# Encoder block on 8 cores: fewer, larger DMAs, inverse denominators by Ln and Exp, the attention mask as a product, weighted sums two steps behind the scores

## The chip, the cores and the metric

The kernel runs on the eight cores of one Trainium2 chip. Each core computes one of the eight sequences of the batch, and the cores exchange nothing. The time is the device time in microseconds of the slowest core. Of the kernel before, three runs are given, and one more execution was profiled.

## The reference, cut to what matters

One sequence is 2048 tokens by 1024 channels. The block has an attention branch, a convolution branch, a gated merge and a feed-forward part.

```python
h = rmsnorm(x, norm1_w); proj = h @ w_in            # q, k, v, conv_in, gate_logits
q = partial_rope(rmsnorm(q)); k = partial_rope(rmsnorm(k))   # 3 groups x 8 heads x 64, 16 of 64 rotated
for g, (window, dilation) in enumerate(((128, 1), (512, 4), (2048, 16))):
    o_g, lse_g = dilated_window_attention(q[g], k[g], v[g], dilation, 64)  # |distance| <= 64
attn = sum(softmax(lse over g)[g] * o_g)            # = sum of numerators / sum of denominators
y_a = attn @ w_o_attn
u = a * sigmoid(b); u = depthwise_conv(u, width 31); u = silu(layernorm(u)); y_b = u @ w_pw_conv
x = x + (g_a * y_a + g_b * y_b) @ w_out             # g = sigmoid(gate_logits + b_gate)
x = x + (silu(gt) * up) @ w_ffn_out                 # gt, up = rmsnorm(x) @ w_ffn_in
```

## The kernel before

Each of the five engines has its program written out by hand, in program order, with semaphores between them. There is no scheduler: an instruction that waits holds everything behind it on its engine. All activations are kept transposed (channels on the 128 partitions, tokens along the row).

**Projections.** For each of the three groups, PE makes q and k in 32 units of 8 matmuls (L360), ACT squares them and makes Ln and Exp of the mean (L630, L636, L639), and DVE scales and writes them as bf16 to `qT` and `kT` (L821, semaphore `s_qn`).

**Rotation.** Two head pairs of q and of k are a half `hi` (six in all, two for each group). The 16 rotated rows of each head are collected in the tiles `rx` and `ry` by 32 DMAs of 8 partitions on SP's queue (L285, L286), turned by DVE (`turn`, L809: the product with the cosine) and POOL (L980, L983: the product with the sine, and the sum), and put back by 16 DMAs (L293, `s_scat`). The next half is collected only after that. DVE turns the first half of a group among the scalings of the projection, and the second half in the first four steps of the attention.

**Attention.** 80 steps (32, 32 and 16 for the groups). In step n PE computes the values of a key block (L375), puts the mask (0 or -30000) in PSUM by a product with the identity (L390, two matmuls of 512 columns), and adds the scores (L407). ACT copies the values (L649, `s_vt`) and makes the exponentials of the 1024 scores (L654, `s_p`) into one of three buffers `pT`. PE then makes the weighted sums (L425) and the sums with ones, which are the denominators (L431), of step n-1. These lie in three PSUM banks, 4 to 6. When a query block has all of its keys, DVE drains its bank into `AD` (`add_up`: L835 a copy in group 0, L837 a sum in the others, `s_acc`), and PE waits for that before it opens the bank again. By the table of steps, in group 0 from its third step on, step n opens the bank that was closed in step n-1. In group 1 every second step does so, and in group 2 each step's second half does.

**Convolution.** PE makes a and b in 16 units (L455, L458) in two buffers each, ACT the sigmoid (L661), DVE the product (L860) and the matrices of the taps (L851). Ahead of the first four units' products DVE makes the reciprocals of a quarter of the denominators each (L857), and POOL multiplies (L1015). 64 DMAs (L299) carry the product into `U`, the layout of the convolution. After the convolution (L473) come the statistics (L478, L479, fed by POOL's casts L1028), the layer norm on DVE and POOL (L871, L875, L1034), Silu on ACT (L682), and 64 DMAs (L305) into `ucT`. ACT waits for all of these before it makes the gates of the first merge block (L692).

**Merge and feed-forward** follow (from L486 on) and are not touched by the change but for their first gates.

## Time and profile before

| | us |
|---|---|
| median of three runs (lowest, highest) | 1458.93 (1458.12, 1460.49) |
| profiled execution, its time | 1458.28 |
| its span, slowest core (core 5) | 1456.6 |
| PE busy, share of the span | 1219.5, 84% |
| DVE / ACT / POOL busy | 559.0 / 498.0 / 233.8 |
| the chain that ended last | PE 65%, SPq 11%, issue 6%, DVE 5%, ACT 5%, DMA 5%, POOL 4% |

PE is TensorE, DVE is VectorE, ACT is ScalarE, POOL is GpSimd, and SPq is the queue on which SP issues DMAs. A busy time says how long an engine worked, not whether anyone waited for it. In the table of 40 slices of 36.4 us, PE is at nine tenths or more in every slice from the 22nd on, and in 8 of the 21 before.

### The profile page before, as it was taken

To read this page: it belongs to the slowest core of one execution; us is meant where nothing else is said; L and a number is where in the kernel's file an instruction comes from. 1 tells how busy PE (TensorE), PEld (TensorE's weight loads), DVE (VectorE), ACT (ScalarE), POOL (GpSimd) and SP (SyncE) were. 2 spreads that over 40 slices of the span, in tenths; PEclk is the share of its full clock that TensorE was granted. 3 is DMA by queue.
4 is the path that set the end of the run, shared out by engine and by line. 5 is a ranking of instruction groups with operands and counts; after the bars stand their busy time and mean duration, and the time that the engine had idled before them with its cause. 6 is when DMAs were issued, how large, how long until landed. Compare 5 with 4: busy or idle time off the path is not lost.

```text
span 1456.6 us, 20296 instructions; the slowest of 8 cores (1449.1 to 1456.6 us)
## 1 busy us (share of the span) xinstructions
PE 1219.5 (84%) x7208; PEld 588.9 (40%) x7208; DVE 559.0 (38%) x633; ACT 498.0 (34%) x739; POOL 233.8 (16%) x237
## 2 busy tenths in 40 slices
PE   3596799939998574495609999999999999999999
PEld 0143464426644451142304444444444444444444
DVE  4742333524433549950522224345123321233124
ACT  3595367815596231023522232333110011100110
POOL 0111400322003402401413212211000010001000
PEclk9998799969999787797859999999999999999999
DMA  9512402114111220017322301031521052100417
GB/s 283 81 29 35 81 4 45 25 34 74 31 30 26 38 55 0 10 37 128 70 72 91 59 0 58 1 87 25 84 38 29 1 88 44 30 15 7 81 46 199
DMA packets 40960, 79.02 MB, mean 54 GB/s; under 512 B 6816, under 2 KB 12960, under 8 KB 39328
## 3 DMA queue, kind: packets, MB, share of 16 engines
q0 software_dynamic: 19888, 37.53, 15.9%
q1 hardware_dynamic: 20976, 40.20, 10.3%
q8 instruction: 61, 1.00, 0.3%
q14 instruction: 35, 0.29, 0.1%
HBM read 93.22 MB, written 8.39 MB: 70 GB/s over the span
## 4 chain that ended last, share of the span: by engine, by line
PE 65%; SPq 11%; issue 6%; DVE 5%; ACT 5%; DMA 5%; POOL 4%; ACTq 0%; DVEq 0%; POOLq 0%
PE ps_all L597 10%; PE ps_all L582 10%; PE ps_all L579 10%; PE ps_all L375 5%; PE ps_all L494 4%; PE ps_all L545 3%; PE ps_all L486 3%; PE ps_all L360 3%; SPq L293 3%; SPq L285 3%; SPq L305 2%; DMA arena<-arena 2%; SPq L286 2%; DMA arena<-xT 2%; PE ps_all L390 2%
## 5 line engine op out<-in xcount | busy, mean ns | idle before, releaser
L360 PE MATMUL ps_all<-arena 128*128 128x512 bf16 x768 | 186.0, 386 | 14.2 <-DVE arena L790 13.4
L748 ACT ACTIVATE arena<-ps_all 128x512 f32<-128x512 f32 x88 | 52.6, 597 | 358.0 <-PE ps_all L579 358.0
L579 PE MATMUL ps_all<-arena 128*128 128x512 bf16 x704 | 166.8, 380 | 2.3 <-DVE arena L944 2.3
L582 PE MATMUL ps_all<-arena 128*128 128x512 bf16 x704 | 167.6, 381 | 0.0
L597 PE MATMUL ps_all<-arena 128*128 128x512 bf16 x704 | 152.4, 379 | 0.0
L944 DVE TENSOR_TENSOR arena<-ps_all,arena 128x512 bf16<-128x512 f32 x88 | 60.8, 692 | 238.4 <-PE ps_all L582 237.1
L360 PEld LDWEIGHTS ps_all<-arena 128*128 128x128 bf16 x768 | 75.1, 99 | 111.5 <-issue 26.5
L821 DVE SCALAR_TENSOR_TENSOR arena<-ps_all,vecs_sb,arena 128x512 bf16<-128x512 f32 x96 | 71.8, 750 | 103.1 <-ACT arena L639 102.7
L375 PE MATMUL ps_all<-arena 128*128 128x256 bf16 (+1 forms) x848 | 106.9, 289 | 0.0
L579 PEld LDWEIGHTS ps_all<-arena 128*128 128x128 bf16 x704 | 68.9, 98 | 85.6 <-issue 2.8
L582 PEld LDWEIGHTS ps_all<-arena 128*128 128x128 bf16 x704 | 69.2, 98 | 84.4 <-issue 2.2
L597 PEld LDWEIGHTS ps_all<-arena 128*128 128x128 bf16 x704 | 68.9, 98 | 83.0
L486 PE MATMUL ps_all<-arena 128*128 128x512 bf16 x256 | 62.1, 387 | 47.7 <-DVE arena L881 46.7
L654 ACT ACTIVATE arena<-ps_all 128x1024 bf16<-128x1024 f32 x80 | 82.0, 1024 | 51.6 <-PE ps_all L407 51.4
L956 DVE TENSOR_TENSOR arena<-ps_all,arena 128x512 f32<-128x512 f32 x96 | 66.4, 692 | 85.3 <-PE ps_all L597 85.3
L837 DVE TENSOR_TENSOR arena<-ps_all,arena 128x512 f32<-128x512 f32 x64 | 67.3, 1089 | 61.9 <-PE ps_all L431 61.8
L963 POOL DMA_DIRECT2D arena<-w_fi x44 | 23.4, 539 | 388.7 <-PE ps_all L582 375.0
L375 PEld LDWEIGHTS ps_all<-arena 128*128 128x128 bf16 (+1 forms) x848 | 80.5, 125 | 12.8 <-issue 2.0
L980 POOL TENSOR_TENSOR arena<-arena 128x512 f32<-128x512 bf16 x24 | 41.2, 1716 | 262.6 <-DMA arena<-arena 260.1
L425 PE MATMUL ps_all<-arena 128*64 128x128 bf16 x640 | 35.2, 231 | 55.8 <-DVE arena L837 35.6
L649 ACT ACTIVATE arena<-ps_all 128x256 bf16<-128x256 f32 (+1 forms) x80 | 34.2, 427 | 119.5 <-PE ps_all L375 116.3
L1041 POOL TENSOR_TENSOR arena<-arena 128x512 bf16<-128x512 f32 x32 | 45.0, 1406 | 179.4 <-DVE arena L889 179.4
(108 smaller groups left out, 1480.6 us busy)
## 6 DMA issues: line engine op xcount, KB each, us to landing
arena<-arena SPq DMA_DIRECT2D x416, 32.0 KB, 1.9
arena<-w_fi POOLq DMA_DIRECT2D x44, 256.0 KB, 4.6
arena<-xT SPq DMA_DIRECT2D x8, 1024.0 KB, 23.4
arena<-w_in_c POOLq DMA_DIRECT2D x32, 256.0 KB, 10.0
outT<-arena SPq DMA_DIRECT2D x32, 256.0 KB, 3.2
arena<-xT SPq DMA_DIRECT2D x3, 2048.0 KB, 13.0
arena<-w_fo POOLq DMA_DIRECT2D x22, 256.0 KB, 11.4
arena<-w_in_c POOLq DMA_DIRECT2D x2, 2048.0 KB, 16.3
```

Source lines behind the costliest of these rows:

```text
L360: mm = e.matmul(psb[i % 4], lhsT=wsl[:, j, kc, :], rhs=hT[:, kc, tk(tb)], start=(kc == 0), stop=(kc == 7))
L375: mm = e.matmul(psb[7][m0:m0 + nk, 256 * vi:256 * vi + 256], lhsT=keys, rhs=wv_view[:, kc, 256 * half:256 * half + 256], start=(kc == 0), ...
L486: mm = e.matmul(psb[p], lhsT=wga[:, c, kc, :], rhs=hT[:, kc, tk(tb)], start=(kc == 0), stop=(kc == 7))
L494: mm = e.matmul(psb[p], lhsT=wgb[:, c, kc, :], rhs=hT[:, kc, tk(tb)], start=(kc == 0), stop=(kc == 7))
L579: mm = e.matmul(GT, lhsT=wff[:, sg, kc, :], rhs=hT[:, kc, tk(tb)], start=(kc == 0), stop=(kc == 7))
L582: mm = e.matmul(UP, lhsT=wff[:, sg + 1, kc, :], rhs=hT[:, kc, tk(tb)], start=(kc == 0), stop=(kc == 7))
L597: mm = e.matmul(psb[4 + v % 4], lhsT=bv(A_W + fi * 512, 1024)[:, c * 128:(c + 1) * 128], rhs=aT[:, fi, tk(tb)], start=(fi == 0), stop=(fi ...
L654: e.activation(out=pT[:, n % 3, :, :, :], in_=ps_all[:, 1024 * (n % 2):1024 * (n % 2) + 1024].rearrange("p (h a t) -> p h a t", h=2, a=2), ...
L821: e.scalar_tensor_tensor(out=T.rearrange("p (r m) -> p r m", r=d)[:, :, tb * w:(tb + 1) * w], in0=residues(psb[k % 4], d), scalar=vecs[:, ...
L837: e.tensor_tensor(out=tile, in0=num, in1=tile, op=ALU.add).then_inc(s_acc, 1)
L944: e.tensor_tensor(out=aT[:, fi, tk(tb)], in0=psb[2 * (u % 2) + 1], in1=sg_t[:, u % 2, :], op=ALU.mult).then_inc(s_a, 1)
L956: e.tensor_tensor(out=x1(c, tb), in0=psb[4 + v % 4], in1=x1(c, tb), op=ALU.add).then_inc(s_res, 1)
```

## The change

**DMAs.** The rows of each head are permuted on the host, so that the 32 rotated rows of a head pair lie together (partitions 48 to 79). A half is then collected by 10 DMAs and put back by 2. The chunk order is now q, q, k, k, and one wait stands ahead of the five DMAs of q and one ahead of those of k. The channels of the convolution are permuted too, and `U` and `ucT` are filled by 16 DMAs each.

**Mask.** It is now 1 or 0. The two identity matmuls of each step go, and DVE multiplies `pT` by the mask in place (`s_mk`), 1024 bf16 elements.

**Order.** PE runs the weighted sums of step n-2 behind the scores of step n. DVE masks step n first and then drains step n-2.

**Denominators.** ACT makes Ln and then Exp with scale -1, on 1024 elements at a time: six of the 16 instructions behind the last steps of group 2, ten after it. DVE's reciprocals go.

**Convolution and layer norm.** The units of the convolution's input take four buffers each (all eight banks), so that PE waits for the last drain before the first unit. The layer norm's subtractions are shared between DVE (10 of 16 tiles, both operations) and POOL (6 of 16). ACT makes the first eight gates before it waits for `ucT`.

```diff
-CHUNKS = [[0, 4, 1, 5], [2, 6, 3, 7]]
+CHUNKS = [[0, 1, 4, 5], [2, 3, 6, 7]]
...
-                for hh in range(2):
-                    for part in range(2):
-                        row, src = 16 * ci + 8 * hh, 64 * hh + 8 * part
-                        e.dma_start(out=rx[64 * part + row:64 * part + row + 8, :], in_=T[src:src + 8, j % 4, :]).then_inc(s_gat, 16)
...
+            for qk, T in ((0, qT), (1, kT)):
+                e.wait_ge(s_qn, 16 * hi + 8 * (qk + 1))
+                if qk == 0 and hi > 0:
+                    e.wait_ge(s_scat, 32 * hi)
+                r0 = 64 * qk
+                e.dma_start(out=rx[r0:r0 + 64, :], in_=T[48:80, rows, :]).then_inc(s_gat, 16)
+                e.dma_start(out=ry[r0:r0 + 16, :], in_=T[56:64, rows, :]).then_inc(s_gat, 16)
...
             e.wait_ge(s_ro, 4 * (hi + 1))
+            e.dma_start(out=qT[48:80, rows, :], in_=rx[0:64, :]).then_inc(s_scat, 16)
+            e.dma_start(out=kT[48:80, rows, :], in_=rx[64:128, :]).then_inc(s_scat, 16)
...
-                for b in range(4):
-                    e.dma_start(out=U[32 * f:32 * f + 32, 4 * cc + b, 4:516], in_=uph[32 * b:32 * b + 32, cc, f, :]).then_inc(s_ud[cc], 16)
+                e.dma_start(out=U[32 * f:32 * f + 32, 4 * cc:4 * cc + 4, 4:516], in_=uph[:, cc, f, :]).then_inc(s_ud[cc], 16)
...
-                    e.matmul(psb[2 * (n % 2) + hh], lhsT=cm[:, M_ID:M_ID + 128], rhs=m, start=True, stop=False)
...
             def weighted_sums(n):
                 st = STEPS[n]
-                e.wait_ge(s_p, n + 1)
+                e.wait_ge(s_mk, n + 1)
...
-            for n in range(STEP0[g], STEP0[g + 1] + 1):
+            for n in range(STEP0[g], STEP0[g + 1] + 2):
                 if n < STEP0[g + 1]:
                     values_and_scores(n)
-                if n > STEP0[g]:
-                    weighted_sums(n - 1)
+                if n >= STEP0[g] + 2:
+                    weighted_sums(n - 2)
...
                 if u == 0:
                     e.wait_ge(s_p, NSTEP)
+                    e.wait_ge(s_acc, 96)
...
+        def inverse(half, i):
+            tb, d = i // 2, AD[:, 1, 2 * half:2 * half + 2, tk(i // 2)]
+            if i % 2 == 0:
+                e.wait_ge(s_acc, 80 + 16 * half)
+                e.activation(out=d, in_=d, func=AF.Ln).then_inc(s_dl, 1)
+            else:
+                e.wait_ge(s_dl, 4 * half + tb + 1)
+                e.activation(out=d, in_=d, func=AF.Exp, scale=-1.0).then_inc(s_rec, 1)
...
-        e.wait_ge(s_uct, 1024)
         for c in range(8):
             gate_a(0, c, (0, 2, 4, 6)[c % 4])
+        e.wait_ge(s_uct, 256)
...
+                if n < STEP0[g + 1]:
+                    st = STEPS[n]
+                    e.wait_ge(s_p, n + 1)
...
+                    e.tensor_tensor(out=p, in0=p, in1=m, op=ALU.mult).then_inc(s_mk, 1)
+                    if 1 <= n - STEP0[g] <= 4:
+                        turn(2 * g + 1, n - STEP0[g] - 1)
+                if n >= STEP0[g] + 2:
+                    e.wait_ge(s_pv, n - 1)
...
+                    add_up(n - 2)
...
-            if u < 4:
-                e.reciprocal(out=AD[:, 1, :, tk(u)], in_=AD[:, 1, :, tk(u)]).then_inc(s_rec, 1)
```

How it moves the instructions is seen at three places. First PE in the middle of group 0, before; L375 is the values, L390 the mask, L407 the scores, L425 the weighted sums (the second part opens a bank) and L431 the denominators.

```order
L375 MATMUL ps_all<-arena 128x256 [waits s_vt]
L375 MATMUL ps_all<-arena 128x256 x7
L390 MATMUL ps_all<-cm_sb 128x512 [waits s_p]
L390 MATMUL ps_all<-cm_sb 128x512
L407 MATMUL ps_all<-arena 128x256 x4
L425 MATMUL ps_all<-arena 64x128 [waits s_p,s_vt]
L425 MATMUL ps_all<-arena 64x128 x3
L425 MATMUL ps_all<-arena 64x128 [waits s_acc]
L425 MATMUL ps_all<-arena 64x128 x3
L431 MATMUL ps_all<-arena,cm_sb 64x128 x8
```

The same place on PE now; L370 is the values, L396 the scores, L413 the weighted sums and L419 the denominators.

```order
L370 MATMUL ps_all<-arena 128x256 [waits s_vt]
L370 MATMUL ps_all<-arena 128x256 x7
L396 MATMUL ps_all<-arena 128x256 [waits s_p]
L396 MATMUL ps_all<-arena 128x256 x3
L413 MATMUL ps_all<-arena 64x128 [waits s_mk,s_vt]
L413 MATMUL ps_all<-arena 64x128 x3
L413 MATMUL ps_all<-arena 64x128 [waits s_acc]
L413 MATMUL ps_all<-arena 64x128 x3
L419 MATMUL ps_all<-arena,cm_sb 64x128 x8
```

The two mask matmuls are gone, the weighted sums wait for DVE's mask instead of ACT's exponentials, and the wait for the drained bank stands where it stood, one step later in the program.

DVE at the start of group 1's attention, now: L857 is the mask, L817 the turn, L845 the drain.

```order
L857 TENSOR_TENSOR arena<-arena,cm_sb 128x1024 [waits s_p] x2
L817 TENSOR_TENSOR arena<-arena 128x512 [waits s_gat,s_ro]
L857 TENSOR_TENSOR arena<-arena,cm_sb 128x1024 [waits s_p]
L817 TENSOR_TENSOR arena<-arena 128x512 [waits s_gat,s_ro]
L857 TENSOR_TENSOR arena<-arena,cm_sb 128x1024 [waits s_pv,s_acc,s_p]
L817 TENSOR_TENSOR arena<-arena 128x512 [waits s_gat,s_ro]
L845 TENSOR_TENSOR arena<-ps_all,arena 128x2x2x128 [waits s_pv]
L857 TENSOR_TENSOR arena<-arena,cm_sb 128x1024 [waits s_p]
L817 TENSOR_TENSOR arena<-arena 128x512 [waits s_gat,s_ro]
L845 TENSOR_TENSOR arena<-ps_all,arena 128x2x2x128 [waits s_pv]
L857 TENSOR_TENSOR arena<-arena,cm_sb 128x1024 [waits s_p]
L845 TENSOR_TENSOR arena<-ps_all,arena 128x2x2x128 [waits s_pv]
```

Each drain stands behind a mask, which waits for the exponentials of a step two later. Before, there were only the turns (L809) and the drains (L837) here.

SP's queue for one half of the rotation, now: L283 to L287 collect, L289 and L290 put back.

```order
L283 DMA arena<-arena 64x1x2048 [waits s_qn,s_scat]
L284 DMA arena<-arena 16x1x2048
L285 DMA arena<-arena 16x1x2048
L286 DMA arena<-arena 16x1x2048
L287 DMA arena<-arena 16x1x2048
L283 DMA arena<-arena 64x1x2048 [waits s_qn]
L284 DMA arena<-arena 16x1x2048
L285 DMA arena<-arena 16x1x2048
L286 DMA arena<-arena 16x1x2048
L287 DMA arena<-arena 16x1x2048
L289 DMA arena<-arena 32x2x2048 [waits s_ro]
L290 DMA arena<-arena 32x2x2048
```

Twelve rows stand where 48 of 8 partitions stood, in four runs of eight and one of sixteen.

## Rows read from the trace of the kernel before

**Rows 1.** Stages: us, PE, PEld, DVE, ACT, POOL busy, clock, DMA share, GB/s.
```profile
124.20:224.80 100.60, 77.89 (x986) 49.09 (x986) 26.23 (x36) 46.98 (x68) 15.67 (x17) 0.88 0.22 40
289.40:393.50 104.10, 79.50 (x1058) 52.28 (x1057) 39.28 (x36) 46.84 (x67) 18.29 (x17) 0.87 0.22 39
457.50:548.80 91.30, 58.97 (x674) 45.03 (x674) 37.69 (x36) 27.86 (x36) 17.93 (x16) 0.81 0.24 44
548.80:651.20 102.40, 64.64 (x259) 26.90 (x258) 86.42 (x37) 10.24 (x16) 25.49 (x18) 0.80 0.06 16
651.20:672.40 21.20, 5.85 (x28) 2.47 (x27) 1.96 (x2) 4.56 (x7) 3.63 (x5) 0.69 0.75 124
707.60:763.70 56.10, 10.50 (x50) 4.61 (x49) 25.94 (x26) 18.84 (x24) 17.89 (x12) 0.61 0.40 85
```

**Rows 2.** Timeline of PE, group 0: start, duration, line, [idle before].
```profile
156.35 0.42 PE L425 MATMUL ps_all<-arena 128*64 128x128 bf16 x4 [17.43 <-DVE arena L835]
...
161.07 1.05 PE L375 MATMUL ps_all<-arena 128*128 128x256 bf16 x8
161.95 0.59 PE L390 MATMUL ps_all<-cm_sb 128*128 128x512 bf16 x2
162.48 0.39 PE L407 MATMUL ps_all<-arena 64*128 64x256 bf16 x4
162.80 0.41 PE L425 MATMUL ps_all<-arena 128*64 128x128 bf16 x8
...
163.37 1.05 PE L375 MATMUL ps_all<-arena 128*128 128x256 bf16 x8
```

**Rows 3.** Timeline of ACT, the exponentials of that step.
```profile
163.03 1.02 ACT L654 ACTIVATE arena<-ps_all 128x1024 bf16<-128x1024 f32 x1 [0.43 <-PE ps_all L407]
```

**Rows 4.** Timeline of DVE: last scaling, a drain of group 0, two of group 1.
```profile
126.39 0.75 DVE L821 SCALAR_TENSOR_TENSOR arena<-ps_all,vecs_sb,arena 128x512 bf16<-128x512 f32 x1 [0.55 <-ACT arena L639]
...
163.55 0.69 DVE L835 COPY arena<-ps_all 128x512 f32<-128x512 f32 x1 [1.61 <-PE ps_all L431]
...
337.62 2.09 DVE L837 TENSOR_TENSOR arena<-ps_all,arena 128x512 f32<-128x512 f32 x2 [1.22 <-PE ps_all L431]
```

**Rows 5.** Groups of instructions by line: DVE's turn, two tiles of SBUF.
```profile
L809 DVE TENSOR_TENSOR arena<-arena 128x512 f32<-128x512 bf16 x24 | 31.7, 1326 | 84.4 <-DMA arena<-arena 84.4
...
L867 DVE TENSOR_TENSOR arena<-arena 128x512 f32<-128x512 f32 x1 | 0.7, 692 | 0.1
```

**Rows 6.** Timeline of DVE: the taps of one unit.
```profile
642.36 1.35 DVE L851 TENSOR_TENSOR arena<-cm_sb,vecs_sb 128x1152 bf16<-128x1152 bf16 x1
```

**Rows 7.** Timeline of SP's queue, the last collecting DMA of a half.
```profile
150.87 0.62 SPq L286 DMA_DIRECT2D arena<-arena  x1
```

**Rows 8.** DMA issues: count, KB each, us to landing; whole run, then 645 to 680.
```profile
arena<-arena SPq DMA_DIRECT2D x416, 32.0 KB, 1.9
...
arena<-arena SPq DMA_DIRECT2D x24, 32.0 KB, 6.3
```

**Rows 9.** Groups by line: the reciprocals, and POOL in the layer norm.
```profile
L857 DVE RECIPROCAL arena<-arena 128x2048 f32<-128x2048 f32 x4 | 51.8, 12944 | 0.1
...
L1034 POOL TENSOR_TENSOR arena<-arena 128x512 f32<-128x512 f32 x11 | 17.8, 1638 | 10.6 <-ACT arena L676 5.4 <-DVE arena L871 5.2
```

**Rows 10.** Chain of waits, start and duration: 8 matmuls of the convolution's input.
```profile
644.29 1.73 PE ps_all L455 x8
```

**Rows 11.** Timeline of POOL behind the last DMA into U.
```profile
669.73 0.88 POOL L1022 DMA_DIRECT2D arena<-w_oa  x1 [17.01 <-DMA arena<-arena]
```

**Rows 12.** Timelines from the last Silu to the first gate.
```profile
719.30 40.05 SPq L305 DMA_DIRECT2D arena<-arena  x64
...
736.22 0.81 ACT L682 ACTIVATE arena<-arena,vecs_sb 128x512 bf16<-128x512 f32 x1 [1.03 <-POOL arena L1034]
...
760.75 1.28 ACT L692 ACT_TABLE_LOAD   x1 [23.72 <-DMA arena<-arena]
```

More of the change, by code:

```diff
@@ L32 @@
 A_WC = 50688
-A_END = 51264
+A_END = 51712
 DIL = (1, 4, 16)
@@ L303, in sp_program @@
             for f in range(4):
-                for b in range(4):
-                    e.dma_start(out=ucT[32 * b:32 * b + 32, cc, f, :], in_=ucph[32 * f:32 * f + 32, 4 * cc + b, :]).then_inc(s_uct, 16)
+                e.dma_start(out=ucT[:, cc, f, :], in_=ucph[32 * f:32 * f + 32, 4 * cc:4 * cc + 4, :]).then_inc(s_uct, 16)
         x4 = xT.rearrange("(c p) t -> p c t", p=128)
@@ L379, in values_and_scores @@
                 if st["half_first"]:
-                    e.wait_ge(s_scat, 256 * (2 * g + half + 1))
+                    e.wait_ge(s_scat, 32 * (2 * g + half + 1))
                 if n < STEP0[g] + 2:
@@ L384, in values_and_scores @@
                     e.wait_ge(s_p, n - 1)
-                for hh in range(2):
-                    if g < 2:
-                        m = cm[:, st["mask"]:st["mask"] + 256].rearrange("p (o t) -> p o t", o=1).broadcast_to([128, 2, 256])
-                    else:
-                        m = cm[:, M_G2:M_G2 + 128].rearrange("p (o t) -> p o t", o=1).broadcast_to([128, 4, 128])
-                    e.matmul(psb[2 * (n % 2) + hh], lhsT=cm[:, M_ID:M_ID + 128], rhs=m, start=True, stop=False)
                 for pr in range(2):
@@ L407, in values_and_scores @@
                                 mm = e.matmul(psb[2 * (n % 2) + hh][m0:m0 + nk, col:col + nq], lhsT=keys[64 * hh:64 * hh + 64],
[L408 to L409 removed]
+                                              rhs=q[64 * hh:64 * hh + 64], start=True, stop=True, tile_position=(64 * hh, m0))
                 mm.then_inc(s_st, 1)
@@ L655, in act_program @@
                              func=AF.Exp, scale=0.125).then_inc(s_p, 1)
+                if g == 2 and n >= HALF0[5] + 2:
+                    inverse(0, n - HALF0[5] - 2)
+        inverse(0, 6)
+        inverse(0, 7)
+        for i in range(8):
+            inverse(1, i)
         for u in range(16):
@@ L869, in dve_program @@
         e.scalar_tensor_tensor(out=crstd, in0=psb[7], scalar=1.0 / 512, in1=crstd, op0=ALU.mult, op1=ALU.subtract).then_inc(s_var, 1)
-        for k in range(16):
+        for i, k in enumerate(LN_DVE):
             e.tensor_tensor(out=yph[k], in0=yph[k], in1=cmean, op=ALU.subtract).then_inc(s_sub, 1)
-            if k in MUL_DVE:
-                e.wait_ge(s_lr, 1)
-                e.wait_ge(s_sub, k + 1)
-                e.tensor_tensor(out=yph[k], in0=yph[k], in1=crstd, op=ALU.mult).then_inc(s_mulv, 1)
+            e.wait_ge(s_lr, 1)
+            e.wait_ge(s_sub, i + 1)
+            e.tensor_tensor(out=yph[k], in0=yph[k], in1=crstd, op=ALU.mult).then_inc(s_mulv, 1)
         def product_a(tb, c, p):
@@ L1030, in pool_program @@
         e.dma_start(out=wgb.rearrange("p c k m -> p c (k m)"), in_=w_in_c[52:60].rearrange("c p n -> p c n")).then_inc(s_wgb, 16)
-        e.wait_ge(s_lr, 1)
-        for k in MUL_POOL:
-            e.wait_ge(s_sub, k + 1)
+        e.wait_ge(s_mean, 1)
+        for i, k in enumerate(LN_POOL):
+            e.tensor_tensor(out=yph[k], in0=yph[k], in1=cmean, op=ALU.subtract).then_inc(s_subp, 1)
+            e.wait_ge(s_lr, 1)
+            e.wait_ge(s_subp, i + 1)
             e.tensor_tensor(out=yph[k], in0=yph[k], in1=crstd, op=ALU.mult).then_inc(s_mulp, 1)
@@ L1127 @@
     inv_lo = (inv_freq64 - inv_hi.astype(np.float64)).astype(f32)
-    for p0, sign in ((0, -1.0), (64, 1.0)):
-        invf[p0:p0 + 64] = np.tile(sign * inv_hi, 8)
-        invf_lo[p0:p0 + 64] = np.tile(sign * inv_lo, 8)
+    for p in range(128):
+        i, part = (p // 2) % 8, (p // 16) % 2
+        invf[p] = inv_hi[i] if part else -inv_hi[i]
+        invf_lo[p] = inv_lo[i] if part else -inv_lo[i]
     vec[:, V_INVF] = invf
@@ L1139 @@
                 if 0 <= j <= 30:
-                    taps[f, :, :, sh, r] = cw[j].reshape(16, 32).T
+                    taps[f, :, :, sh, r] = cw[j].reshape(4, 32, 4).transpose(1, 0, 2).reshape(32, 16)
     vec[:, V_CW:V_CW + 576] = taps.reshape(128, 576)
```

111 lines of the change are left out of this document (53 added, 58 removed).

## The prediction

> **What bounds the kernel now.** I read the page's slices first, then the stretches of each stage, then PE's timeline and the releaser of each of its gaps, and last the queues of DVE and SP behind these gaps. From 763.7 us on PE is busy almost throughout, and the change leaves that part alone. What can be won lies before. There the reader sees six stretches in which PE works for 77.9 of 100.6, 79.5 of 104.1, 59.0 of 91.3, 64.6 of 102.4, 5.9 of 21.2 and 10.5 of 56.1 us [rows 1]: three attentions, the convolution's input, its start, and the layer norm. The three projections and the convolution itself stay as they are.
>
> In the attentions the gap of 17.4 us before PE's row at 156.35 is the largest [rows 2]. Its named releaser is a drain on DVE, but that drain is queued behind DVE's turn, which waits for the last of 32 collecting DMAs, issued at 150.87 [rows 7]. So SP's issue rate, about .65 us for each DMA, is the bound there. Outside the gaps a step of group 0 takes 163.37 - 161.07 = 2.30 us, in which PE is never idle [rows 2]. In the convolution's input four reciprocals hold DVE for 51.8 us [rows 9], with the first products behind them. Behind 719.30 it is SP again, 64 issues in 40.05 us, and ACT waits for their landing until 760.75 [rows 12].
>
> **A step of the attention, the disputed term.** Of the 2.30 us the two mask matmuls take about .43 to .53 (.53 from the start of L390 to that of L407) [rows 2]. PE's own work is then .88 values, .32 scores and .57 sums: 1.77. But the change adds a wait. The weighted sums that open a bank wait for a drain. That drain is now queued on DVE behind the mask of a later step, and this mask waits for that step's exponentials. From a start of scores to the next-but-one start of scores on PE the loop is: .55 to the start of the exponentials and 1.02 for them [rows 2, 3]; .15 to DVE (a hand-over took .16 from the scores' end at 162.87 to 163.03); the mask, .69; the drain, .69 [rows 4]; .15 back to PE; three quarters of the sums, .43; the values, .88. That is 4.56, and I take 4.5, since two DVE rows in line overlap a little (two drains took 2.09 together, [rows 4]). So a step takes 2.25 us in group 0, not 1.77: the removed matmuls bring .05 a step instead of .53. In group 1 the drain is 1.05 (2.09 / 2, [rows 4]): 4.86 / 2 = 2.43, slower than before. In group 2 the values are twice as many: 5.74 / 2 = 2.87. While PE waits, the weighted sums, the values of the next step and its scores wait behind.
>
> The mask has no row: it is a product of two bf16 tiles of 1024. By elements its nearest row is the taps' 1.35 us for 1152 [rows 6], which makes 1.22 between it and the .69 for 512. By bytes it is the f32 product of two SBUF tiles of 512 elements, .69 [rows 5]. I take .69, since it moves the same 2048 bytes for each operand; 1.22 is the upper end. It adds .53 to each loop of two steps.
>
> The Trainium skill (VectorE: DVE Perf Modes, "The perf-mode tier table") gives a product of two bf16 tiles in SBUF twice the rate of f32; by that the mask is .69 us too. No row here shows it.
>
> **Starts and ends of the attentions.** The second half's five k DMAs can be issued when the last scaling is done, 126.39 + .75 = 127.1, 2.9 us behind the first values [rows 4]. With 5 x .65 us and a landing of 1.9 to 2.6, they are there at 8.5 [rows 7, 8], where 29 us were needed. Then DVE makes turn, mask, turn, mask, turn, drain; a turn is 1.1 in group 0 and up to 1.6 in the others (1.33 in the mean, [rows 5]). So the drain that PE needs comes at about 13.9, and the scores of step 5 start at 15.4. In group 1 this is 17.1. In group 2 each step drains twice (2.1), and the scores of the first step of the second half (its ninth) start at 30.7, by when POOL's four quarters (4 x 3.8) and two DMAs are through.
> The tail grows: the last exponentials, mask, drain and sums of two steps come after the last scores, 4.2 and 4.5 us in groups 0 and 1. In group 2 PE must also wait for the last drains: .55 + 1.02 + .15 + .69 + three pairs of drains of 2.1, less overlap, is 8.6.
> - Group 0: 15.4 + 26 x 2.25 + 4.2 = 78.1, before 100.5: -22.4.
> - Group 1: 17.1 + 26 x 2.43 + 4.5 = 84.8, before 104.1: -19.3.
> - Group 2: 30.7 + 7 x 2.87 + 8.6 = 59.4, before 91.3: -31.9.
>
> The six Ln and Exp in group 2 (an ACT row of 1024 takes 1.02, [rows 3]) lie behind the exponentials: they end 2.7 us after the scores' start, and the next copy is due at 2.9, so they cost nothing. If a step fell to 2.7 they would begin to show.
>
> **The convolution's input.** 16 units of two runs of 8 matmuls at 1.73 us [rows 10] are 55.4, against 102.4. Ten Ln and Exp (about 9 us behind the last drain), a table load of 1.3, a sigmoid and a product put the first freed bank at 12 us; PE needs it at 4 x 3.46 = 13.8. DVE then needs 2.0 to 2.8 us a unit against 3.46. -47.0. If ACT is later by more than 2 us, the rest shows one for one.
>
> **The start of the convolution.** POOL casts the first statistics only after all of `U` has landed. Before, 16 DMAs of the last quarter were issued over ten us, and landed at 669.7 [rows 11], 18.5 behind the last unit. Now there are four: product 1.6, SP .6, three issues to 4.1, and a landing between 1.9 and 6.3 [rows 8]. These are four times as large and lie beside a 2 MB weight load, so I take 7.5, and 11.6 for the landing. With POOL's .5 and 2.7 to PE it is 14.8 against 21.2: -6.4 (ends: -12 and -3). PE's new wait for the last product is hidden, as the three convolutions ahead take 7.1 us.
>
> **The layer norm.** POOL and DVE get 12 and 20 products of SBUF tiles for 11 and 21. Alone one takes .69 on DVE, and POOL's took 1.64 [rows 5, 9]. The two were busy 17.9 and 25.9 us in this stretch [rows 1], mostly slowing each other, so I expect no gain, and 1 us more at the start. Then the end: the last Silu at 737.0, a table load 1.28, gate and product. In the kernel before the table load came at 760.75 [rows 12]; now it comes at 738: -21.7 with the 1 us. The 40 us of DMAs are now 10 us, and the last four end about 743, while PE has four units of 2.6 us to do.
>
> **Sum.** 22.4 + 19.3 + 31.9 + 47.0 + 6.4 + 21.7 = 148.7 from the profiled execution's 1458.3 (span 1456.6) is 1309.6. The median of the runs is .65 above that execution: 1310.
>
> **The rivals.**
> - The mask at 1.22 us. 80 steps x .27 and the starts' and tails' 2: 1333. For it is that no two-source DVE row here runs at the double rate.
> - The loop doesn't close, because drains are found done: then a step is 1.77, in group 2 2.65. 27 x .48 + 27 x .66 + 7 x .2, and 2 from the start of group 2, is 34: 1276. Against it is the order on DVE.
> - The larger DMAs land later, at 6.3 us and more, in the starts too [rows 8]: 4 or 5 us in each of three starts, 3 in the convolution's start, some in the layer norm: 1330. The 6.3 was beside a weight load, which is absent in the attentions.
> - Slower than before: the clock. The granted clock of the attentions is .81 to .88 of full now [rows 1], a mixture of 2.4 GHz in the steady steps and 1.2 GHz around the gaps. If PE's new short waits of about half a microsecond in each step held it at 1.2 GHz from the first attention to the end of the convolution's input, the input would take 55 us more (twice 1.73, [rows 10]), the two projections between about 55 each (32 units of the same 8 matmuls), and the attentions some 55, where PE's 1.77 a step would double but the loop's share on DVE and ACT would not: 1530. It decides from two thirds of that on (220 x .67 = 148). Against it: the clock before is low in proportion to the gaps of 17 us, and these shrink.
>
> The Trainium skill (TensorE: Matmul & The Clock Gate, "A second HAM failure mode: psum-queue depth-cycling") tells of a kernel in which short idle times between groups of matmuls made the clock go back and forth; by that the last rival would hold in part.
>
> **How the numbers follow.** The forecast 0.58, the mask 0.17, no loop 0.09, later DMAs 0.14, the clock 0.02. The likeliest's own range is 1300 to 1322. For 8 in 10 I take 1288 to 1338, which takes in the mask's upper end and the DMAs, and leaves the loop's absence out. What this kernel's measurement tells from no change is about .2%. Faster 0.98, within 0.01, slower 0.01.
>
> **What would show it.** Right: scores starting every 2.25, 2.4 and 2.9 us in the three groups, with PE idle before the second part of the weighted sums and the drain as releaser; a mask row of .69; 55 us from the first to the last unit of the input; PE's gap in the layer norm ending about 3.5 us behind the last Silu. Wrong: steps of 1.8, a mask of 1.2, gaps with a DMA as releaser, or a clock well under 0.9 in the attentions' middle.

## The result and the profile after

The changed kernel took 1348.09 us (median of 4 runs, 1347.29 to 1348.94) against 1459.26 (1458.12 to 1460.49) of the kernel before beside it: ratio 0.9238, interval 0.9222 to 0.9254. Where below only a fastest run is given, some cores had a lower clock in the others; the ratios leave out those in which a whole die was over 1% longer, and still hold the rest. The gain is 111 us where 149 were forecast, and the time lies 10 us above the range. Direction and place of every gain came as written. The sizes of the three attention terms and of the convolution's start did not, and two terms were missing: the kernel's start, and PE's lower clock behind a gap.

The stretches of the profile after (core 2, span 1346.5 us), with the columns of [rows 1], which they answer: the three attentions, the convolution's input, its start, and the wait in the layer norm.

```profile
core 2: us, PE busy (x) PEld busy (x) DVE busy (x) ACT busy (x) POOL busy (x), PEclk, DMA share, GB/s
128.10:213.33 85.23, 65.82 (x922) 43.81 (x923) 50.08 (x68) 45.34 (x68) 16.40 (x17) 0.94 0.27 44
278.21:373.77 95.56, 67.37 (x994) 47.47 (x994) 62.90 (x68) 45.44 (x68) 18.96 (x17) 0.91 0.28 44
438.36:508.90 70.54, 50.76 (x641) 42.01 (x642) 52.78 (x54) 34.71 (x45) 17.82 (x19) 0.89 0.33 54
508.90:566.50 57.60, 57.33 (x250) 25.44 (x254) 32.35 (x30) 17.64 (x24) 24.75 (x16) 0.96 0.13 28
566.50:585.69 19.19, 6.08 (x29) 2.59 (x29) 1.96 (x2) 4.55 (x7) 3.59 (x5) 0.82 0.77 138
620.60:654.13 33.53, 10.51 (x48) 4.65 (x49) 26.90 (x25) 18.69 (x24) 19.73 (x13) 0.69 0.60 118
```

| stretch | before | forecast | after | miss |
|---|---|---|---|---|
| start to the first values | 124.2 | 124.2 | 128.1 | +3.9 |
| attention, group 0 | 100.5 | 78.1 | 85.2 | +7.1 |
| attention, group 1 | 104.1 | 84.8 | 95.6 | +10.8 |
| attention, group 2 | 91.3 | 59.4 | 70.5 | +11.1 |
| convolution's input | 102.4 | 55.4 | 57.6 | +2.2 |
| convolution's start | 21.2 | 14.8 | 19.2 | +4.4 |
| layer norm | 56.1 | 34.4 | 33.5 | -0.9 |

The misses add up to 38.6 us, the difference between the forecast span (1456.6 - 148.7 = 1307.9) and the measured one.

In the steady steps of group 0, PE's timeline (start, duration, line, [idle before]) shows the forecast loop. Every second step, the second part of the weighted sums (L413) waits for a drain of DVE:

```profile
162.72 0.39 PE L396 MATMUL ps_all<-arena 64*128 64x256 bf16 x4
163.04 0.42 PE L413 MATMUL ps_all<-arena 128*64 128x128 bf16 x8
163.29 0.39 PE L419 MATMUL ps_all<-arena,cm_sb 128*64 128x128 bf16 x8
163.61 1.05 PE L370 MATMUL ps_all<-arena 128*128 128x256 bf16 x8
164.59 0.39 PE L396 MATMUL ps_all<-arena 64*128 64x256 bf16 x4
164.91 0.30 PE L413 MATMUL ps_all<-arena 128*64 128x128 bf16 x4
165.83 0.30 PE L413 MATMUL ps_all<-arena 128*64 128x128 bf16 x4 [0.62 <-DVE arena L843]
165.94 0.42 PE L419 MATMUL ps_all<-arena,cm_sb 128*64 128x128 bf16 x8
166.29 1.05 PE L370 MATMUL ps_all<-arena 128*128 128x256 bf16 x8
167.27 0.39 PE L396 MATMUL ps_all<-arena 64*128 64x256 bf16 x4
...
145.17 0.42 PE L413 MATMUL ps_all<-arena 128*64 128x128 bf16 x4 [5.09 <-DVE arena L843]
...
145.95 1.89 PE L370 MATMUL ps_all<-arena 128*128 128x256 bf16 x8
...
508.90 3.19 PE L446 MATMUL ps_all<-arena 128*128 128x512 bf16 x7 [2.85 <-DVE arena L845]
...
585.69 0.59 PE L469 MATMUL ps_all<-arena,cm_sb 128*128 128x512 bf16 x1 [11.35 <-POOL arena L1043]
```

Scores start at 162.72, 164.59 and 167.27: 4.55 us for two steps, 2.28 each (forecast 2.25). In group 1 short ones of 1.77 to 1.89 alternate with long ones of 3.06 to 3.18 (2.48 in the mean; forecast 2.43), and group 2's last four take 2.84 to 3.16 (3.01; forecast 2.87). The gap at 145.17 answers the 17.43 us of [rows 2]. Behind it the values (L370) take 1.89 us where they take 1.05 in the steady steps: the granted clock was .50 from 145.17 to 148.30, which is 1.2 GHz, and 1.00 from 162.72 to 171.80, which is 2.4 GHz.

Behind that gap stands DVE's timeline, and here is the row that the sum had wrong. The first mask rows of the group are .69 us, as taken. But from 137.87 on the masks (L857) and turns (L817) take 1.64 to 1.75 (up to 1.91 and 2.23 in the other two groups):

```profile
137.26 0.69 DVE L817 TENSOR_TENSOR arena<-arena 128x512 f32<-128x512 bf16 x1 [1.26 <-DMA arena<-arena]
137.87 1.66 DVE L857 TENSOR_TENSOR arena<-arena,cm_sb 128x1024 bf16<-128x1024 bf16 x1
139.44 1.75 DVE L817 TENSOR_TENSOR arena<-arena 128x512 f32<-128x512 bf16 x1
141.12 1.64 DVE L857 TENSOR_TENSOR arena<-arena,cm_sb 128x1024 bf16<-128x1024 bf16 x1
142.68 1.74 DVE L817 TENSOR_TENSOR arena<-arena 128x512 f32<-128x512 bf16 x1
144.35 0.68 DVE L843 COPY arena<-ps_all 128x512 f32<-128x512 f32 x1
```

### The profile page after: what moved, and what is told of

It is laid out like the page before. It is cut to its first block, busy times and chain, and to the rows that moved or that the text cites. A ratio compares the mean times of both kernels' runs of the same rounds, so it can differ in the third digit from the quotient of the medians.

```text
span 1346.5 us, 19762 instructions; the slowest of 8 cores (1338.6 to 1346.5 us)
## 1 busy us (share of the span) xinstructions
PE 1177.3 (87%) x6958; PEld 575.7 (43%) x7048; DVE 569.2 (42%) x708; ACT 509.1 (38%) x755; POOL 236.4 (18%) x238
## 3 DMA queue, kind: packets, MB, share of 16 engines
q0 software_dynamic: 19888, 37.50, 17.1%
## 4 chain that ended last, share of the span: by engine, by line
PE 66%; ACT 9%; DVE 9%; issue 7%; DMA 5%; SPq 2%; POOL 1%; ACTq 0%; DVEq 0%; POOLq 0%
PE ps_all L589 11%; PE ps_all L574 11%; PE ps_all L571 11%; PE ps_all L355 5%; PE ps_all L486 4%; PE ps_all L537 4%; PE ps_all L478 3%; PE ps_all L370 3%; DMA arena<-arena 3%; ACT arena L655 3%; DMA arena<-xT 3%; ACT arena L637 2%; DVE arena L845 2%; PE ps_all L446 2%; PE ps_all L449 2%
## 5 line engine op out<-in xcount | busy, mean ns | idle before, releaser
L370 PE MATMUL ps_all<-arena 128*128 128x256 bf16 (+1 forms) x848 | 106.0, 287 | 6.9 <-ACT arena L650 6.6
L971 DVE TENSOR_TENSOR arena<-ps_all,arena 128x512 f32<-128x512 f32 x96 | 66.4, 692 | 85.3 <-PE ps_all L589 85.3
L857 DVE TENSOR_TENSOR arena<-arena,cm_sb 128x1024 bf16<-128x1024 bf16 x80 | 65.1, 813 | 72.3 <-ACT arena L655 71.6
L413 PE MATMUL ps_all<-arena 128*64 128x128 bf16 x640 | 41.8, 232 | 54.9 <-DVE arena L845 36.0
L370 PEld LDWEIGHTS ps_all<-arena 128*128 128x128 bf16 (+1 forms) x848 | 79.4, 125 | 21.2 <-issue 10.2
```

What stands on the lines that cost most here:

```text
L370: mm = e.matmul(psb[7][m0:m0 + nk, 256 * vi:256 * vi + 256], lhsT=keys, rhs=wv_view[:, kc, 256 * half:256 * half + 256], start=(kc == 0), ...
L857: e.tensor_tensor(out=p, in0=p, in1=m, op=ALU.mult).then_inc(s_mk, 1)
L971: e.tensor_tensor(out=x1(c, tb), in0=psb[4 + v % 4], in1=x1(c, tb), op=ALU.add).then_inc(s_res, 1)
```

## The experiments

The theory: (a) the loop over mask, drain and sums sets the steps; (b) the masks and turns beside POOL's turns are slow because both engines work on SBUF tiles at once; (c) U's last DMAs are slow because of the weight load beside them. Each rival is in the text of its run. All runs were timed beside the kernel before; the differences below are against the changed kernel's 1348.1.

**Drains ahead of the mask.** In DVE's loop over the steps, the drain of step n-2 with its waits moves ahead of the mask of step n:

```
+                if n >= STEP0[g] + 2:
+                    e.wait_ge(s_pv, n - 1)
+                    ...
+                    add_up(n - 2)
                 if n < STEP0[g + 1]:
                     ... mask, turn
```

> DVE makes the drains of step n-2 ahead of the mask of step n, so that a sum no longer waits for a later step's exponentials. The loop theory expects each step of scores to follow the last at PE's own work, 1.87 us in groups 0 and 1 (2.28 and 2.50 in the changed kernel) and about 2.7 in group 2, the rows of the sums without idle time behind a drain, and 20 to 35 us less in all: 1313 to 1328. The rival, that steps are bound by another thing (the exponentials of ACT, the number of waits, contention for PSUM), expects the same intervals and within 3 us of the changed kernel's 1348.

Measured: 1313.2 (1312.2 to 1314.2), ratio 0.8987 (0.8949 to 0.9024): -35. PE's timeline in group 0 no longer has idle time in a step:

```profile
165.09 0.41 PE L396 MATMUL ps_all<-arena 64*64 64x256 bf16 x8
165.43 0.41 PE L413 MATMUL ps_all<-arena 128*64 128x128 bf16 x8
165.68 0.39 PE L419 MATMUL ps_all<-arena,cm_sb 128*64 128x128 bf16 x8
166.00 1.05 PE L370 MATMUL ps_all<-arena 128*128 128x256 bf16 x8
166.98 0.39 PE L396 MATMUL ps_all<-arena 64*128 64x256 bf16 x4
```

Most steps are 1.87 us in group 0 and 1.77 to 2.02 in group 1. The attentions fall from 85.2, 95.6 and 70.5 to 71.8, 77.8 and 68.3. Of the 33 us, 23 lie in the steps, 7 in the starts and 4 in the tails. The loop is shown, and the rival out. In group 2 little is won: its steps were 3.01 against PE's own 2.84, and the largest gap left there (6.75 us) is a wait for a DMA.

**POOL's part of the turns cut away**, on the tiles of the second halves (512 columns to 8):

```
-            e.tensor_tensor(out=b, in0=y, in1=sn, op=ALU.mult).then_inc(s_ys, 1)
+            e.tensor_tensor(out=rb[:, 0:8], in0=ry[:, 512 * q:512 * q + 8], in1=stab[:, 0:8], ...   (hi odd; the sum likewise)
```

> POOL's two products in the turns of the three second halves are cut from 512 to 8 columns, so that part of the rotation is left out; DVE's part is whole. If DVE's masks and products there (1.64 to 1.9 us each) are slow because POOL works on the same tiles' memory at the same time, they fall to about .7, the step that waits for the turns starts 3 to 4 us sooner in each group, and the whole is 8 to 12 us shorter. If they are slow by themselves (by the operands' form), they stay at 1.6 and more.

Measured: 1327.3 in one run: -21, where 8 to 12 were expected. DVE's timeline at the same place:

```profile
134.78 0.69 DVE L817 TENSOR_TENSOR arena<-arena 128x512 f32<-128x512 bf16 x1 [2.37 <-DMA arena<-arena]
135.38 0.69 DVE L857 TENSOR_TENSOR arena<-arena,cm_sb 128x1024 bf16<-128x1024 bf16 x1
136.00 0.69 DVE L817 TENSOR_TENSOR arena<-arena 128x512 f32<-128x512 bf16 x1
136.60 0.68 DVE L857 TENSOR_TENSOR arena<-arena,cm_sb 128x1024 bf16<-128x1024 bf16 x1
```

The same instructions on the same tiles take .69 when POOL is still, so (b) holds. The attentions are 80.3, 90.1 and 62.6: 18.4 us less. Of this, 14.6 lie in the starts, which take 15.7, 18.6 and 31.7 us instead of 19.7, 22.9 and 37.9. This counts both what the slowing costs and, in group 2, the wait for POOL's own turns, which are gone too; it is an upper end for the slowing alone. The Trainium skill (GPSIMD Engine Reference, its table of SBUF interfaces) says that POOL's interface to SBUF is shared with DVE and contended when DVE reads two SBUF inputs. The rows agree: the mask and the turn have two such inputs and grow, while the drain at 144.35, a copy out of PSUM, stays at .68.

**POOL's two rows as copies of one tile.**

```
-            e.tensor_tensor(out=b, in0=y, in1=sn, op=ALU.mult)...
+            e.tensor_copy(out=b, in_=y)...        (hi odd)
...
-            e.tensor_tensor(out=x, in0=rb, in1=a, op=ALU.add)...
+            e.tensor_copy(out=x, in_=a)...        (hi odd)
```

> In the second halves' turns POOL's product and sum of two tiles become copies of one tile of the same size, so that part of the rotation is left out; DVE's part is whole. If it is the second operand that makes POOL and DVE hold each other up, DVE's masks and turns beside them fall to .7 us and the whole comes near the 1327 of the run with POOL's rows cut to 8 columns. If any row of POOL over these tiles does it, they stay at 1.6 us or more, and the whole near 1345.

Measured: 1347.3 in one run, but the clock of cores 6 and 7 was lower in it (.957 against .970 to .973); cores 0 to 5 end at 1323.5 to 1334.0, so the rows of core 1 are read. Neither expectation is met: while POOL copies, masks and turns take 1.09 to 1.10, between .69 and 1.66.

```profile
133.68 1.10 DVE L857 TENSOR_TENSOR arena<-arena,cm_sb 128x1024 bf16<-128x1024 bf16 x1
134.70 1.09 DVE L817 TENSOR_TENSOR arena<-arena 128x512 f32<-128x512 bf16 x1
```

So it does not take two operands on POOL's side. A lighter row of POOL costs less (most take .82 to 1.13 us here, 1.4 to 1.7 in group 0 of the changed kernel); how the share is dealt out isn't settled.

**The second halves' turns on DVE alone**, all three products, at first with POOL free to go on, then with its weight loads held until the collecting DMAs have landed:

```
+                if hi % 2:
+                    e.tensor_tensor(out=y, in0=y, in1=sn, op=ALU.mult).then_inc(s_ys, 1)
+                    ...
+                    e.tensor_tensor(out=rx[:, cols], in0=ry[:, cols], in1=ra[:, cols], op=ALU.add).then_inc(s_ro, 1)
 POOL:
-            for q in range(4):
-                turn(2 * g + 1, q)
+            e.wait_ge(s_gat, 160 * (2 * g + 2))        (second run only)
```

> All three products of each quarter of the second halves' rotation are made by DVE, and POOL does nothing there. If two engines that take both operands from SBUF slow each other (the masks and turns of 1.6 to 1.9 us), every DVE row there falls to about .7: a quarter takes 2.1 us of DVE, the first gap in groups 0 and 1 stays within 1 us of now (two quarters stand ahead of the first drain), the steps behind it lose their long masks, and in group 2 the wait for the rotated half shrinks by 4 us or more: 4 to 12 us less in all. If POOL is not the cause, DVE gets eight more rows of 1.6 us in each group, and the whole is 10 to 30 us slower.

> As the run with DVE's turns alone, but POOL issues the next group's weight loads only when the second half's collecting DMAs have landed (in that run it issued them at 123.1, beside the collecting, which then landed 7.3 us behind the last issue where it had been 2.4). If those loads were what made it slower (1354.8), the landing is 2.5 us again, DVE's rows stay at .7 to 1.1 us, and the whole is 4 to 12 us below the changed kernel's 1348. If DVE's added rows are what costs, it stays at 1350 or more.

Measured: the first, ratio 0.9368 (0.9291 to 0.9446) with its fastest run at 1356.8, 9 us slower than the changed kernel; the second 1344.3 (fastest 1341.2), ratio 0.9238 (0.9185 to 0.9290). The first is slower, as its rival had it, but not for the rival's reason: its DVE rows are .69, and no turn could begin until 137.76. The idle time there is 7.05 us behind a DMA, where the run with POOL's rows cut away had 2.37. POOL, with no turns to make, issued eight loads of 256 KB at 123.10, beside the collecting.

```profile
123.10 4.31 POOL L985 DMA_DIRECT2D arena<-w_in_c  x8 [8.14 <-PE ps_all L355]
...
137.76 0.69 DVE L817 TENSOR_TENSOR arena<-arena 128x512 f32<-128x512 bf16 x1 [7.05 <-DMA arena<-arena]
```

Held back, the turn begins 2.41 us behind the mask ahead of it again. But the first drain comes no sooner, since three full quarters (nine products) stand ahead of it: the sums that wait for it start 17.3 us behind the first values, where it had been 17.1. So three fast products of DVE give no more than one slow one beside POOL. The median is 4 us lower, but the ratio is that of the changed kernel, so no gain is shown.

**The first weights and the convolution's weights.** Two lines of POOL's program take another place, each in a run of its own:

```
-                if g == 0 and j == 4:
+                if g == 0 and j == 1:
                     e.wait_ge(s_x[7], 16)
```

> POOL waits for x before the second of its weight loads, where the changed kernel issues two of them before the wait. If the second load slows the loading of x, the first projection matmul comes about 2.5 us sooner (51.7 to about 49) and the whole is 2 to 3 us shorter. If the later start is the state of the chip from run to run, or the larger table of constants, nothing changes.

```
-        e.dma_start(out=wga..., in_=w_in_c[44:52]...).then_inc(s_wga, 16)
         for cc in range(4):
             e.wait_ge(s_ud[cc], 64)
+        e.dma_start(out=wga..., in_=w_in_c[44:52]...).then_inc(s_wga, 16)
```

> The load of the convolution's second weights (2 MB) is issued behind the landing of U instead of beside U's last four DMAs. If that load delays them, they land in about 3 us instead of 11.5, the wait of PE's L469 falls from 11.35 to about 3 us, and the whole is 7 to 9 us shorter (1339 to 1341). If the landing is slow by the size of the DMAs or their number of descriptors, it stays at 10 us or more, and the time is unchanged. Should the weights be missing at the second part of the convolution, a wait of PE for a DMA appears there.

Measured: the first, 1344.8 to 1347.4, ratio 0.9212 (0.9151 to 0.9272), too little for this measurement. Its cause shows in the start of the first projection, in the mean of the eight cores: 48.7 before, 48.5 here, and 49.8 to 50.3 in the twelve other kernels here with two loads ahead. The profile after itself has 51.3. So the order of the loads is worth 1.5 us, and that profile's further 1.3 are scatter.
The second: 1338.5 (1336.9 to 1340.5), ratio 0.9160 (0.9121 to 0.9200), -9.6. PE's wait falls from 11.35 to 3.67, and the largest time to landing of U's DMAs from 11.5 to 4.3. These are the answers for the line of U's DMAs, of the changed kernel:

```profile
L295 SPq DMA_DIRECT2D arena<-arena x16: 547/604/2316, 527.3 to 571.0; - x16
...
DMA to landing us min/median/max: 2.9/4.0/11.5
```

and of the run:

```profile
L295 SPq DMA_DIRECT2D arena<-arena x16: 547/587/1666, 529.0 to 567.0; - x16
...
DMA to landing us min/median/max: 3.0/3.6/4.3
...
574.87 0.59 PE L469 MATMUL ps_all<-arena,cm_sb 128*128 128x512 bf16 x1 [3.67 <-POOL arena L1043]
```

So (c) holds. The forecast named this load as its reason for 7.5 us, and it took 11.5.

**The layer norm on DVE alone.**

```
-    LN_POOL = [1, 4, 7, 9, 12, 14]
+    LN_POOL = []
```

> DVE makes all 32 products of the layer norm and POOL none (it made 12). The theory of mutual slowing expects 32 rows of .70 us in line, 22.4 us in all, and an end about 3 us sooner than with POOL's help: 1345. If DVE's 1.55 to 1.75 us were a property of these products and not of POOL's work beside them, the 32 take over 50 us and the whole is 22 to 28 us slower.

Measured: 1345.0 (lowest 1344.1), ratio 0.9222 (0.9204 to 0.9240): -3, as expected. The intervals of the two ratios overlap, so the 3 us are at the edge of what is shown; PE's wait at the end of this stretch falls from 22.97 to 20.53. Beside POOL, DVE's rows in the changed kernel read:

```profile
633.50 1.75 DVE L887 TENSOR_TENSOR arena<-arena 128x512 f32<-128x512 f32 x1
635.35 1.56 DVE L890 TENSOR_TENSOR arena<-arena 128x512 f32<-128x512 f32 x1
```

and alone:

```profile
633.63 0.69 DVE L890 TENSOR_TENSOR arena<-arena 128x512 f32<-128x512 f32 x1
634.24 0.69 DVE L887 TENSOR_TENSOR arena<-arena 128x512 f32<-128x512 f32 x1
...
650.75 3.57 PE L478 MATMUL ps_all<-arena 128*128 128x512 bf16 x8 [20.53 <-DVE arena L896]
```

DVE alone makes a product every .70 us; the two engines together make two in about 1.66. Twelve products given to the second engine made the whole no faster than giving it none, and by these runs 3 us slower.

**Single parts undone.** The rotation's DMAs in pieces of 8 partitions (32 and 16 in each half):

> Undoes one part of the change: the DMAs of the rotation go in pieces of 8 partitions again (32 collecting and 16 returning ones in each half, ten and two in the changed kernel). SP's issue rate, .65 us each, should bring back a gap of about 17 us in each attention: 25 us or more from the first values to the landing of the second half's k, and 45 to 60 us more in all. If the collecting was hidden behind the products anyway, under 10 us.

The reciprocals on DVE:

> Undoes one part: the four reciprocals of DVE (12.9 us each) in the place of the exponentials of negative logarithms on ACT. As before the change, the first bank of the convolution's input is then freed 12.9 us and more behind the last drain, and each quarter of the input waits for a reciprocal: the stretch from the first to the last unit grows from 57.6 to about 100 us, 40 to 45 us more in all. A rival, that it was the table loads or the waits of ACT, expects under 15 us.

The DMAs of `U` and of the transposed output in 64 pieces each:

> Undoes one part: the DMAs of U and of the transposed convolution's output go in 64 pieces each again (16 in the changed kernel). At .63 us an issue, the last quarter of U takes 10 us to issue in place of 2.5, and the second set 40 us from the first Silu at 628 on, so that it lands at about 670, where PE wants it at about 664 and ACT later: 6 to 10 us more at the convolution's start and 5 to 10 more behind the layer norm, 12 to 18 in all. If both were hidden (the first by the casts' wait, the second by the products), under 4.

| undone | time, fastest run | ratio (interval) | against 1348 | where |
|---|---|---|---|---|
| rotation's DMAs | 1444.3 | 0.9916 (0.9884 to 0.9947) | +96 | attentions +18, +17, +27; the start and the two projections between 19 together (core 1 of the profile, 80 longer) |
| reciprocals | 1381.1 | 0.9503 (0.9444 to 0.9561) | +33 | input 93.4 instead of 57.6 |
| convolution's DMAs | 1370.7 | 0.9402 (0.9287 to 0.9516) | +22 | PE waits 14.60 and 16.58 |

The second gives less than its 40 to 45, the third more than its 12 to 18. The first exceeds its text, because the new code has one wait for all of q and one for all of k: with 16 DMAs ahead of each, DVE's turn for the first half waits 7.44 us inside a projection. So this isn't the kernel before's collecting, which went chunk by chunk: the 96 us are more than the change itself won by these DMAs, and the coarse waits can only be had with few DMAs. In the third, PE's timeline shows the second set on the critical path, 64 issues in 46.88 us:

```profile
638.39 46.88 SPq L302 DMA_DIRECT2D arena<-arena  x64
...
687.18 3.57 PE L488 MATMUL ps_all<-arena 128*128 128x512 bf16 x8 [16.58 <-DMA arena<-arena]
```

The mask by the identity matmul again, with sums two steps behind:

```
+                    e.matmul(psb[2 * (n % 2) + hh], lhsT=cm[:, M_ID:M_ID + 128], rhs=m, start=True, stop=False)
-                    e.tensor_tensor(out=p, in0=p, in1=m, op=ALU.mult).then_inc(s_mk, 1)
```

> Undoes one part: the mask is again an identity matmul ahead of the scores, and DVE has no mask row; weighted sums stay two steps behind. The loop theory: the drain is then no longer behind a mask, and a step takes what PE has to do, 1.87 + .53 = 2.40 us in group 0 (2.28 with the product), 2.40 in group 1 (2.50), and about 3.4 in group 2 (2.9 to 3.1): within 8 us of the changed kernel's 1348 in all, so that moving the mask brought next to nothing. If the mask product was worth its half microsecond in each of 82 steps, the whole is 35 to 43 us slower.

Measured: 1329.4, ratio 0.9113 (0.9098 to 0.9128): 19 us faster than the changed kernel, where neither expectation had it faster by more than 8. PE's timeline in group 0 is the one of [rows 2] again, steps of 2.30 with no idle time (155.22 to 157.52):

```profile
155.22 0.39 PE L402 MATMUL ps_all<-arena 64*128 64x256 bf16 x4
155.54 0.41 PE L419 MATMUL ps_all<-arena 128*64 128x128 bf16 x8
155.78 0.39 PE L425 MATMUL ps_all<-arena,cm_sb 128*64 128x128 bf16 x8
156.11 1.05 PE L370 MATMUL ps_all<-arena 128*128 128x256 bf16 x8
156.99 0.59 PE L385 MATMUL ps_all<-cm_sb 128*128 128x512 bf16 x2
157.52 0.39 PE L402 MATMUL ps_all<-arena 64*128 64x256 bf16 x4
```

The attentions are 80.3, 84.8 and 69.0, 17 us less. Group 0's steady steps are as long as with the product, and those of group 1 .15 shorter; with some long steps that are gone this is 7 us. Five come from the starts, where no mask stands among the slowed rows ahead of the drain: the step behind the turns starts 5.8 and 9.1 us behind the one before it, in place of 8.5 and 11.75. Five more come from the tails, which have no mask ahead of the last drains. In the order that the change gave it, the mask product was a loss. With the drains ahead of it, it was not: that run took 1313.2, 16 us less than this one.

The sums one step behind, mask product kept:

```
-                if n >= STEP0[g] + 2:
-                    weighted_sums(n - 2)
+                if n >= STEP0[g] + 1:
+                    weighted_sums(n - 1)        (DVE's drains likewise)
```

> Undoes one part: the weighted sums one step behind the scores, as before the change, with the mask product kept. The loop over a mask, the drain behind it and the sums that wait for that drain has the same members: steps as now, 2.28 and 2.50, and the three ends a step shorter: within 6 us of 1348. If two steps of lag are what hides exponentials and mask, steps grow to 2.8 us and more, and the whole is 20 to 50 us slower.

Measured: 1338.7 and 1343.4, ratio 0.9197 (0.9172 to 0.9222), 5 to 9 us faster. Steps are 1.87 and 2.68, as in the changed kernel. The second step of lag bought nothing here, and made the tails 1.1, 1.4 and 2.6 us longer.

**Combinations.** All edits together; the same without the turns on DVE; and with these in group 2 alone. Here the layer norm has four subtractions ahead of its wait for ACT as well.

> All edits together: drains ahead of the mask (-35 alone), the convolution's weights behind U (-9.6), the first weights behind x (-1.5), the layer norm on DVE alone (-3) with four subtractions ahead of the wait for ACT (-2 more), and the second halves' turns on DVE with the loads held (-4 to -12). If these are independent, 1348 less 55 to 63: 1285 to 1293. If the turns on DVE cost as much as they give, once drains stand ahead of masks, about 1297.

> The combination without the turns on DVE: drains ahead of the mask, the two weight loads moved, the layer norm on DVE. Single gains of 35, 1.5, 9.6 and 3, with 2 for the four subtractions ahead, give 1297 if they are independent. The run of all five gave 1307 with the cores of one die at a clock of .955 and 18 us longer than the others (1285): if that comes of the turns on DVE, here all cores end within 10 us of each other; if it comes of the denser work ahead of the convolution, it is seen here too and the slowest core ends at about 1312.

> The combination of four edits (1295.3), with the second half's turns on DVE alone in group 2 only. In the run of all five this stretch, from the first values of group 2 to the convolution's input, took 63.9 us on an undisturbed core against 70.4 in the combination of four: 6 us less, 1289. If the lower clock of the run of all five comes of the denser work in group 2, one die ends 15 us and more later than the other again, and the whole is 1300 or more.

| kernel | median | ratio (interval) | attentions |
|---|---|---|---|
| all five | 1307.4 | 0.8961 (0.8943 to 0.8979) | 70.9, 78.1, 63.9 |
| without the turns on DVE | 1295.3 | 0.8847 (0.8782 to 0.8912) | 70.3, 78.5, 70.4 |
| turns on DVE in group 2 | 1290.6 | 0.8846 (0.8826 to 0.8866) | 70.1, 77.6, 63.3 |

The second came 2 us below the sum of the single gains (1297, of which 2 for the four subtractions were never measured alone), so the gains add up. In the third, PE's wait for a DMA ahead of group 2's second half is gone. This is the row in the second kernel:

```profile
438.47 0.61 PE L396 MATMUL ps_all<-arena 64*128 64x128 bf16 x8 [6.39 <-DMA arena<-arena]
```

The DMAs that PE waits for there put the turned rows back. POOL issues eight loads of 256 KB at 427.09, right behind its last turn and beside them, and they land 9.1 us (median of two) behind their issue. In the third kernel the loads went at 409.99, and the two land in 4.7. So part at least of what was won there is again the place of the loads. With a median of 1290.6 against a forecast of 1289 it is the fastest kernel here by time, 57 us below the changed one. By ratio it is level with the second, as the kernel before beside that one had runs of up to 1470.5. In the kernel with all five, two to six cores in each of four runs end about 18 us behind the rest (1304.7 against 1284.9) at a granted clock of about .955 in the place of .975. The loss lies in one stretch: in the profile, cores 0 and 1 were granted .81 of the full clock from 480 to 530 us, where cores 2 and 3 had 1.00, and they stay at about that until some 630 us. It isn't the denser group 2, since the third has that, and it isn't this kernel alone: cores 6 and 7 of the run with POOL's copies show the same stretch, and one run of the kernel before has two cores at 1466 and 1468 beside 1452 to 1461. What starts it stays open.

## Why the prediction was wrong

- **A step of the attention: right.** 2.28 for 2.25, 2.48 for 2.43, 3.01 for 2.87, the drain as releaser, mask rows of .69 where POOL is still, and the run with drains first. PE's own work was mis-sized: from values to scores .98, not .88, so 1.87 and not 1.77. While the loop binds, this costs little: some 3 us over the steady steps. The rival of the clock is out: with PE idle for .62 us in every second step, the granted clock was 1.00.
- **Starts of the attentions: the step that failed.** From the first values to the scores of step 5 (step 8 in group 2) the sum had 15.4, 17.1 and 30.7 us. They took 19.7, 22.9 and 37.9: 17.3 of the 29.0 us missed. Three terms of it were too small. First, the sum had turns of 1.1 to 1.6 us with masks of .69 between them. Ahead of the first drain a mask between two turns took 1.64 to 1.91, and the turns behind it 1.74 to 2.12. So from the first turn to the end of the drain it was 7.8 us instead of 5.4 in group 0 and 9.8 instead of 7.2 in group 1. The forecast had seen this slowing in the layer norm ("mostly slowing each other") and had not carried it to the mask, whose place the change puts among POOL's turns. Second, the collected rows were there at 9.2, 10.4 and 11.2 us, not at 8.5. Third, from the drain to the scores it was 2.7 us and not 1.5, since PE's clock was at .50 behind the gap. So the starts without POOL's rows, 15.7, 18.6 and 31.7, are near the forecast in part by luck: turns of .69 made up for the clock. In group 2 PE also waited 2.35 us for the DMAs that put the turned rows back, beside POOL's weight loads.
- **The rest of the 29.0:** 11.0 lie in the steps behind the starts, 3 of them the mis-sized steady step and 8 single long steps (one of 5.2 us in group 1, two of over 4 in group 2), and .8 in the tails.
- **The convolution's start: right mechanism, wrong size.** 11.5 us to the landing beside the 2 MB load against the 7.5 taken. The rival with later DMAs came true in part: here, and by .7 to 2.7 us in the attentions' starts.
- **The kernel's start: missing.** The new order of the chunks puts a second weight load ahead of the wait for `x`; the change part by part had no term for it. It costs 1.5 us, of the 3.9 in this profile; the rest is scatter of this execution, as the first values come at 123.8 to 125.6 in the runs that change only the attentions.
- **The convolution's input:** 57.6 for 55.4. Its first two runs of 8 matmuls took 2.99 and 2.72 us from start to start against the steady 1.73 [rows 10], behind the idle 2.85 us. The granted clock was .50 and .63 in them and 1.00 behind them. This had been left out.
- **The layer norm: right**, 33.5 for 34.4. **The shares of the parts:** undoing single parts gives +96 (too high, as said), +33 and +22 us, so the DMAs and the denominators carry the gain, and the mask's product took 19 of it back. The rival of a slow mask (1333) had the direction right, but not the reason: it is not the row's form but its neighbour.
- **A reading:** the gap of 17.4 us at 156.35 was called the largest in the attentions; group 1 had one of 17.9. Nothing in the sum hangs on it.

## What to carry to other kernels

- When a change puts a new instruction on an engine, read its price in the stretch where it will stand, beside the neighbours that it will have there, and not where it runs alone.
- Queue what another engine waits for ahead of what merely comes next: the order of drain and mask on DVE was worth 35 us here.
- An engine or queue that is freed does its next thing sooner: when POOL lost its turns, its weight loads fell on the DMAs that everyone waited for, and behind its last turn of group 2 they did so in the changed kernel too.

## What the runs showed of the hardware

- DVE and POOL with products of SBUF tiles at once: a row of DVE takes 1.5 to 2.2 us instead of .69; a copy out of PSUM stays at .68. POOL's 12 products made the kernel 3 us longer than none.
- U's last DMAs (128 KB each) land in 3.0 to 4.3 us with no load beside them and in up to 11.5 beside a load of 2 MB; the collecting DMAs landed about 5 us later beside eight loads of 256 KB, and two that put the turned rows back in 9.1 us instead of 4.7.
- One of two nearly equal kernels was granted a lower clock on two or more cores: .81 for 1.00 through some 150 us, .955 for .975 in the mean, and 18 us of a span of 1285.
